# A two-layer decoder trunk (retention, then top-k sparse attention, each with an MLP): work reordered at its joints, a PSUM ring changed, and the first layer's MLP weights cast to bf16 in DRAM scratch

**Profile.** One profiled execution on the slowest core, in us unless ns is written; L12 is line 12 of the kernel. 1 busy time (PEld: TensorE's weight loads), 2 busy tenths in 40 slices (PEclk: granted clock), 3 DMA queues, 4 the chain that ended last, 5 costly groups with the idle time before them and its releaser, 6 DMA issues.

```text
span 2682.0 us, 38388 instructions; the slowest of 8 cores (2660.5 to 2682.0 us)
## 1 busy us (share of the span) xinstructions
PE 2099.8 (78%) x9136; PEld 867.5 (32%) x9136; DVE 1380.7 (51%) x2300; ACT 951.1 (35%) x1866; POOL 1037.8 (39%) x1155
## 2 busy tenths in 40 slices
PE   3668888889775997596987764867888796678999
PEld 1223333334332443242332321322223232233444
DVE  3544444434323574365777612658987886313334
ACT  2333333423210121252444631322355465752111
POOL 3224343423222342376454112577656462001332
PEclk8789999989888999797988986877989898899999
DMA  7503231354969656545334277442323022137653
GB/s 174 103 11 48 48 51 29 66 122 137 171 166 131 122 82 143 133 101 101 72 72 91 54 135 214 114 89 46 52 53 67 21 60 49 28 90 150 126 81 93
DMA packets 262622, 247.74 MB, mean 92 GB/s; under 512 B 146576, under 2 KB 212496, under 8 KB 262160
## 3 DMA queue, kind: packets, MB, share of 16 engines
q0 software_dynamic: 81376, 96.77, 24.4%
q1 hardware_dynamic: 181040, 148.52, 20.6%
HBM read 243.18 MB, written 65.54 MB: 115 GB/s over the span
## 4 chain that ended last, share of the span: by engine, by line
PE 55%; DVE 10%; issue 10%; DMA 10%; ACT 5%; POOL 5%; SPq 3%; DVEq 1%; ACTq 0%; POOLq 0%
PE ps L800 12%; PE ps L789 11%; PE ps L737 6%; PE ps L811 4%; PE ps L716 4%; PE ps L777 4%; PE ps L854 3%; DMA arena<-mlp_w_up 2%; PE ps L843 2%; PE ps L831 2%; DMA arena<-og_ret 2%; POOL arena L1470 2%; PE ps L845 2%; SPq L1555 2%; PE ps L824 2%
## 5 line engine op out<-in xcount | busy, mean ns | idle before, releaser
L800 PE MATMUL ps<-arena 128*128 128x512 bf16 x2048 | 512.2, 402 | 86.2 <-DVE arena L1129 38.5
L789 PE MATMUL ps<-arena 128*128 128x512 bf16 x2048 | 480.7, 390 | 57.1 <-DMA arena<-mlp_w_up 30.1
L1129 DVE TENSOR_TENSOR arena<-arena,ps 128x512 f32<-128x512 f32 x512 | 337.7, 682 | 231.6 <-PE ps L800 228.6
L1413 POOL TENSOR_TENSOR arena<-arena 128x512 bf16<-128x512 f32 x256 | 272.1, 1068 | 442.6 <-ACT arena L931 431.0
L1470 POOL TENSOR_TENSOR arena<-arena 128x512 f32<-128x512 f32 (+3 forms) x280 | 309.6, 1106 | 229.8 <-DVE arena L1212 213.6
L931 ACT ACTIVATE arena<-ps 128x512 f32<-128x512 f32 x256 | 151.5, 594 | 582.3 <-PE ps L789 540.4
L800 PEld LDWEIGHTS ps<-arena 128*128 128x128 bf16 x2048 | 199.3, 101 | 353.6 <-issue 154.0
L789 PEld LDWEIGHTS ps<-arena 128*128 128x128 bf16 x2048 | 198.7, 100 | 313.0 <-issue 97.5
L737 PE MATMUL ps<-arena 128*128 128x512 bf16 x1024 | 250.1, 394 | 23.9 <-ACT arena L896 17.9
L1009 ACT ACTIVATE arena<-ps 128x512 bf16<-128x512 f32 x272 | 157.3, 592 | 207.9 <-PE ps L834 205.0
L1212 DVE TENSOR_SCALAR arena<-ps,arena 128x512 f32<-128x512 f32 (+3 forms) x280 | 181.6, 665 | 62.0 <-PE ps L824 33.2
(11 more groups left out here) (115 smaller groups left out, 2561.7 us busy)
## 6 DMA issues: line engine op xcount, KB each, us to landing
arena<-mlp_w_up POOLq DMA_DIRECT2D x32, 1024.0 KB, 10.7
arena<-mlp_w_down POOLq DMA_DIRECT2D x32, 1024.0 KB, 9.0
xs<-arena SPq DMA_DIRECT2D x48, 512.0 KB, 3.0
arena<-xs SPq DMA_DIRECT2D x48, 512.0 KB, 9.0
arena<-x SPq DMA_DIRECT2D x32, 512.0 KB, 6.2
arena<-ret_w_in POOLq DMA_DIRECT2D x8, 1024.0 KB, 29.5
og_ret<-arena SPq DMA_DIRECT2D x64, 128.0 KB, 2.1
hn_m<-arena SPq DMA_DIRECT2D x32, 256.0 KB, 2.3
```

The lines of the kernel that those rows point to most:

```text
L789: ins = pe.matmul(out=ps[bk][:], lhsT=wup[:, kk, j * 128:(j + 1) * 128], rhs=hT[:, kk, tb * 512:(tb + 1) * 512], start=(kk == 0), stop=(kk ...
L800: ins = pe.matmul(out=ps[bk][:], lhsT=b["uT"][:, j, t * 128:(t + 1) * 128], rhs=wdn[:, j, half * 512:(half + 1) * 512], start=(j == 0), st ...
L1129: dve.tensor_tensor(out=xs, in0=xs, in1=ps[X.bank[(kind, n)][0]][:], op=ALU.add).then_inc(sem["dn_d"], 1)
L1413: pool.tensor_tensor(out=b["uT"][:, j, tb * 512:(tb + 1) * 512], in0=r, in1=r, op=ALU.mult).then_inc(sem["up_p"], 1)
```

**Timings so far.**

| what | value |
|---|---|
| median of the runs, lowest, highest | 2682.86 us, 2680.34 us, 2833.58 us |
| the profiled execution | 2683.59 us; span of its slowest core 2682.0 us |
| spans of the eight cores | 2660.5 to 2682.0 us |
| PE / DVE / POOL / ACT busy | 78% / 51% / 39% / 35% of the span |
| mean granted TensorE clock of that core | 0.899 |

**Task.**

```
for layer 0 (retention) and layer 1 (sparse attention):
    h = rmsnorm(x, attn_norm)
    retention: q, k (rotary), v, g = h @ w_in; 4 heads, chunks of 128 tokens
               state = state * decay + k^T v;  o = (q k^T * mask) v + q state
               x += (rmsnorm(o) * silu(g)) @ w_out
    sparse:    q (8 heads), k, v (2 groups), index q (8 heads of 64), index k = h @ w_in
               score = sum over heads of relu(qi . ki) * wi; keep the 256 best causal keys
               x += softmax(q k over the kept keys) v @ w_out
    h = rmsnorm(x, mlp_norm);  x += square(relu(h @ w_up)) @ w_down      (4096 wide)
```

**Modification.**

- **PSUM rings.** `qk` cycles through banks 4, 5 and 7; the transposes have bank 6 alone.
- **First loads.** q and k weights of head 0 at the start, v and g after the second norm; head 1's two pairs after norms 12 and 16; the positions, broadcast to all partitions, come in four parts.
- **Scratch.** In steps 2 to 9 of the retention POOL issues two DMAs each (`cw`), 16 in all, that read float32 `mlp_w_up` and `mlp_w_down` of layer 0 from DRAM and write them as bf16 to DRAM (`cwu`, `cwd`), 1 MiB each. Both MLP passes of layer 0 (32 loads) then read from these. Layer 1's 32 loads stay as they were.
- **First MLP.** The transpose for output tile 15 comes ahead of the eight residual loads; `dpos` a little later; the five `dwin` loads are spread from 0.4 to 0.9 of the pass.
- **Between the halves.** The eight table loads and the first two `dt` transposes move ahead of the residual loads, the `ht` transposes are spread over the last `dn` units, and two `up` units fewer stand ahead of the projections.
- **Attention.** `P` follows `L` three places later (`LAG`), attention begins at 0.12 of a stage where it began at 0.07, and the first stage of each half gets 12 more `need`, so more MLP units. (The 0.45 start for its scores meets no other stream in that merge, and the order shows scores from the stage's start.)

```diff
         if s == 4:
             out.append(("wor4",))
+        if 2 <= s < 10:
+            out.append(("cw", s - 2))
         if s == 12:
             out.append(("wor12",))
...
     out = [("xbl", qt)]
-    for i in range(len(seq) + 2):
+    for i in range(len(seq) + LAG):
         if i < len(seq):
             out.append(("L", qt) + seq[i])
-        if i >= 2:
-            out.append(("P", qt) + seq[i - 2])
-            if seq[i - 2][1] == nk - 1:
-                out.append(("ev", qt, seq[i - 2][0]))
+        if i >= LAG:
+            out.append(("P", qt) + seq[i - LAG])
+            if seq[i - LAG][1] == nk - 1:
+                out.append(("ev", qt, seq[i - LAG][0]))
     return out + [("oo", qt), ("xd", qt), ("n1", "m1", qt), ("ns", "m1", qt)]
 
...
-def sparse_proj(H):
+def sparse_proj(H, first):
     t0 = H * HT
-    out = [("dt", t0), ("dt", t0 + 1)]
+    out = [("dt", t0), ("dt", t0 + 1)] if first else []
...
-        streams = [(u, lo, 1.0) for u, lo in ((X, 0.0), (B, 0.0), (C, 0.07)) if u]
+        streams = [(u, lo, 1.0) for u, lo in ((X, 0.0 if m >= 0 else 0.45), (B, 0.0), (C, 0.12)) if u]
+        if m < 0:
+            need += 12.0
...
-    P.extend(merge((loads + tail, 0.0, 0.9), (m0a[:10], 0.0, 1.0)))
-    rest = m0a[10:]
-    P.extend(merge((rest, 0.0, 1.0), ([("dpos",), ("dwin", 0)], 0.05, 0.12),
+    first, m0a = m0a[:10], m0a[10:]
+    P.extend(merge((tail, 0.0, 0.9), (loads, 0.3, 1.0), (first, 0.0, 1.0)))
+    P.extend(merge((m0a, 0.0, 1.0), ([("dpos",)], 0.08, 0.1), ([("dwin", 0, i) for i in range(5)], 0.4, 0.9),
                    ([("dtab", i) for i in range(8)], 0.15, 0.95)))
...
     P.extend(m0a_t)
     P.extend([("xm", 0, 1, t) for t in range(HT)])
-    D0 = [(sparse_proj(0), 75.0)] + [(u, nd) for u, nd in sparse_stages(0)]
+    D0 = [(sparse_proj(0, True), 75.0)] + [(u, nd) for u, nd in sparse_stages(0)]
     D0[1] = ([("ds", 0)] + D0[1][0], D0[1][1])
-    D0[-1] = ([("dwin", 1)] + D0[-1][0], D0[-1][1])
+    D0[-1] = (merge(([("dwin", 1, i) for i in range(5)], 0.0, 0.7), (D0[-1][0], 0.0, 1.0)), D0[-1][1])
     P.extend(m0b[:9])
     P.extend(deal(m0b[9:], D0))
-    P.extend([("ht", 1, 0, i) for i in range(HT)])
-    P.extend(m0b_t)
-    P.extend([("xm", 1, 0, t) for t in range(HT)] + [("dp1",)])
-    D1 = [(sparse_proj(1), 75.0)] + [(u, nd) for u, nd in sparse_stages(1)]
+    P.add("dp1")
+    P.extend([("ht", 1, 0, i) for i in range(4)])
+    early = []
+    for u in m0b_t:
+        early.append(u)
+        if u[0] == "ns" and u[2] in (HT + 1, HT + 2):
+            early.append(("dt", u[2] - 1))
+        if u[0] == "ns" and u[2] in (HT + 4, HT + 5, HT + 6, HT + 7):
+            early.append(("ht", 1, 0, u[2] - HT))
+    P.extend(early)
+    P.extend([("xm", 1, 0, t) for t in range(HT)])
+    D1 = [(sparse_proj(1, False), 75.0)] + [(u, nd) for u, nd in sparse_stages(1)]
     D1[1] = ([("ds", 1)] + D1[1][0], D1[1][1])
     Z = [("ht", 1, 1, i) for i in range(5)]
     D1[-1] = (merge((D1[-1][0], 0.0, 1.0), (Z, 0.6, 0.9)), D1[-1][1])
-    P.extend(m1a[:9])
-    P.extend(deal(m1a[9:], D1))
+    P.extend(m1a[:6])
+    P.extend(deal(m1a[6:], D1))
     P.add("dend")
     P.extend([("ht", 1, 1, i) for i in range(5, HT)] + [("xm", 1, 1, t) for t in range(HT)])
     P.extend(m1a_t + m1b + m1b_t)
...
-    rings = {"all": list(range(8)), "pb": [6, 7], "q": [4, 5], "c": [0, 1, 2, 3], "six": list(range(6))}
+    rings = {"all": list(range(8)), "pb": [6], "q": [4, 5, 7], "c": [0, 1, 2, 3], "six": list(range(6))}
...
-    def load_ret(h):
...
-        for nm, c0, w in (("wq", h * RDK, RDK), ("wk", 1024 + h * RDK, RDK), ("wv", 2048 + h * RDV, RDV),
-                          ("wg", 4096 + h * RDV, RDV)):
+        for nm, c0, w in ((("wq", h * RDK, RDK), ("wk", 1024 + h * RDK, RDK)),
+                          (("wv", 2048 + h * RDV, RDV), ("wg", 4096 + h * RDV, RDV)))[part]:
...
-    load_ret(0)
+    load_ret(0, 0)
...
-            if n == 7:
-                load_ret(1)
+            if n == 1:
+                load_ret(0, 1)
+            elif n in (11, 15):
+                load_ret(1, n // 4 - 2)
...
+        elif kind == "cw":
+            g = key[0]
+            pool.dma_start(out=X.cwu[g], in_=I["mlp_w_up"][0][:, g * FG:(g + 1) * FG].rearrange(
+                "(k p) f -> p k f", p=128)).then_inc(sem["cw%d" % g], 16)
+            pool.dma_start(out=X.cwd[g], in_=I["mlp_w_down"][0][g * FG:(g + 1) * FG, :].rearrange(
+                "(j p) n -> p j n", p=128)).then_inc(sem["cw%d" % g], 16)
...
-            if isdn:
+            if k < 2:
+                pool.wait_ge(sem["cw%d" % g], 32)
+                pool.dma_start(out=b[("wu%d", "wd%d")[isdn] % slot], in_=(X.cwu, X.cwd)[isdn][g]
+                               ).then_inc(sem["ws%d" % slot], 16)
+            elif isdn:
                 pool.dma_start(out=b["wd%d" % slot], in_=I["mlp_w_down"][k // 2][g * FG:(g + 1) * FG, :].rearrange(
                     "(j p) n -> p j n", p=128)).then_inc(sem["ws%d" % slot], 16)
...
+            wait_all(pool, X, "sel0" if key[0] else "ret")
+            c0, c1 = CB[key[1]]
+            pool.dma_start(out=b["win"][:, :, c0:c1],
+                           in_=I["dsa_w_in"][0][:, c0:c1].rearrange("(k p) f -> p k f", p=128)
+                           ).then_inc(sem["w_in"], 16)
...
+    def load_positions(tb):
+        q = slice(tb * 512, (tb + 1) * 512)
+        dma(b["posi"][:, q], I["positions"][q].partition_broadcast(128), "c_pos%d" % tb)
...
+            load_positions(0)
             dma(b["inv"], K["inv128"], "c_inv")
-            dma(b["posi"], I["positions"].partition_broadcast(128), "c_pos")
...
+            if t % 4 == 0:
+                load_positions(t // 4)
...
+        X.cwu = [dt("cwu%d" % g, [128, KT, FG], BF16, kind="Internal").ap() for g in range(NG)]
+        X.cwd = [dt("cwd%d" % g, [128, NJ, D], BF16, kind="Internal").ap() for g in range(NG)]
```

17 lines of the change are left out of this document (6 added, 11 removed).

**After the run.** Run time went down by 4.7%.

The changed kernel takes 2551.88 us, the median of three runs (2551.75 to 2559.14), against 2682.86 before: ratio 0.9525, 95% interval 0.9486 to 0.9564. Forecast 2555, range 2515 to 2625. The profiled execution's slowest core spans 2557.6 us at a mean granted clock of 0.912; the eight cores lie between 2523.4 and 2557.6.

A forecast was written before the change was run, and what follows sets the result against it. PE is busy most of the span, so only its idle stretches could go, mostly waits for DMAs at the joints. Terms 3 + 26 + 0 + 47 + 10 + 32 + 5 + 6 = 129 us off 2683.6 gave 2555, range 2515 to 2625.

The forecast's parts named there:

- The start, -3: Start of the kernel: the first g weights arrive 3 us earlier because less position data is loaded ahead; bounds 0 and -8.
- The qk ring, -26: Retention: a third PSUM bank for qk removes 26 us of PE's 43.6 us waits for DVE's product; bounds -12 and -38.
- The conversions, 0: Retention steps 2 to 9: the 16 conversions cost no time, fitting POOL's slack and 190 us of free DMA time.
- Into the first MLP, -47, and projections 0, -10: Joints into the first MLP and projections 0: shorter waits for loads and transposes give 47 and 10 us.
- (b): Into the first MLP: tile 15's transpose, moved ahead of eight residual loads, lands in time; 11 us of an 11.23 us wait.
- (c): First MLP: the 15.44 us wait at 824.42 for weights behind converting loads and SP's constants shrinks by 9 us.
- (d): First MLP: the 14.69 us wait at 874.89 for a load behind five `dsa_w_in` loads goes; 15 us.
- Into projections 8, -32: Between the halves: projections start 36 us earlier, behind the sixth `up`, less 4 for the third input; bounds -20 and -40.
- Sparse stages, -5 and -6: Sparse attention of the two halves: more MLP units and the attention order save 5 and 6 us; each bound +8 and -15.
- Given back: Rival, whole kernel: waits go as forecast but others replace them, so about half the gain remains; 2620 us, chance 0.20.
- No faster: Rival, layer 0 MLP loads: ready bf16 loads land no faster, the scratch buys nothing, 18 us lost; 2573 us, chance 0.12.
- Choke: Rival, retention: conversions delay head 3's weights on POOL's queue and PE stalls; 2733 us, slower, chance 0.05.

**Why the prediction held, and where its steps did not.**

The time was right to 3 us because misses of both signs cancelled, which was luck: up to the first output projection 12 us more came than was forecast, from there to projections 0 another 8 more; ahead of projections 8 came 6 less, and in the second half, where 6 were to be gained, 8 were lost.

**The start, -3.** Not seen: with the ring put back the first output projection comes at 549, 5 us above the 544 of before, about what the conversions cost. The wait for g weights moved by 1.2 us and a second one stands behind it.

**The qk ring, -26.** The step that failed most: 46 us, beyond its bound of 38. Its waits were sized too low (36 us of idle time went; I counted 26 of 43.6, taking off 18 for waits that would follow, and these came to 7), and the clock behind short waits was not in the term at all, 13 us. I had priced it at the joints only.

**The conversions, 0.** They fit into the free time of the DMA engines as forecast (9.1 us each, between the bounds of 7.1 and 11.0), but the price was wrong: some 4 us in the retention. I looked at whether POOL and the engines have room, and not at how long others wait behind them: the 128 KB stores landed after 9.5 us where it was 1.7, and DVE waited for them. POOL's idle 1.16 us was also less than the 1.8 us of a pair of issues; what that costs by itself is not shown.

**Into the first MLP, -47, and projections 0, -10.** 65 us came where 57 were forecast, and the waits went where the prediction said. Ahead of the first `dn` it is 24 for 21, and (b), 11, is shown by its undoing; behind it 41 for 36. (c) and (d) were to take 24 us of waits for `up` weights and took 26. What failed is the sharing out among the edits. By my terms the scratch is worth 12 us in the stretch behind the first `dn` (6 in (c), 6 at projections 0) and the moved loads 17; undone, they cost 32 and 28. I added terms on one set of DMA engines as if they were independent. With the loads early the largest wait is DVE's for small constants, 35.93 us, which is in no term; without the scratch the waits are for the weights themselves, 17.20 and 22.41 us, where 3.68 and 14.52 stand with it. Why two edits that touch the same engines help so much more together was not taken further.

**Into projections 8, -32.** 25 of it came (31 with the stage's 5 or 6; undoing gives 21). The sign that I had named against the prediction came true: the last `dn` units stalled by 11.24 us in one place. But most of that stood there before; the waits for DVE grew by 3 us, from 16.1 to 19.3, which is near the 4 that I allowed. The step that failed is that projections start right behind the sixth `up` without a wait ahead of it: the fifth `up` waited 15.73 us for its own transposes, now spread behind the last stores, a wait that I had not priced. The 4 us at the third projection did not come.

**Sparse stages, -5 and -6.** The first came, 6 (scores to last output 379 before, 373 after), but not by the attention edits: with these undone it stays 373. What brought it is open. The second has the wrong sign, +8. I counted the two `up` that move inside at nothing, and took ACT's exponentials, which did go down by 17.5 us, for time on the path. Both `qd` waits stayed as said, the second 2 us above the range given.

**The rivals.** "Given back" was true at projections 8 and in the second half only. "No faster" fell in two ways (the landing times; 21 to 32 us when the scratch is undone, 18 forecast). "Choke" fell: head 3's weights are issued at 355.36, 121.4 us after head 2's, so a step takes 30.4 us, and behind the conversions PE waits for no weights of the retention. One step, 33.9 us, is longer than the 32.8 given.

**What to carry to other kernels.**

Price waits on one set of DMA engines as a stretch, not one by one: two edits worth some 10 us each alone were worth 41 together, and what was late with only one of them was the small transfer beside bulk ones. A bulk transfer with room on the engines still delays small ones: look for whom a late store or constant holds. A short wait costs its length and a slower clock behind it, and for waits spread through a dense stretch the second was 13 us on 36. At a joint write down, for each queue, what the next stage's first units need, and put everything not needed for 20 us (a residual, tables) behind it, then fill the remaining latency with independent matmuls behind the last unit of the chain.

**What the hardware showed that was not expected.**

A DRAM to DRAM conversion that writes 1 MiB of bf16 took 9.1 us of the 16 engines, 16 of them side by side with the weights of two heads at a share of 0.91 from 165 to 415 us, and PE lost some 4 us to it. Small stores felt it more: 128 KB landed after a median of 9.5 us where it was 1.7. Four DMA transposes queued right behind 3 MiB of plain loads held SP's queue for 11.19 us, where single ones elsewhere took it 1.3 each and eight in a row, with no such loads right ahead, 11.66.
